# Row tiles of a two-mixer layer's statistics: loaded by group from buffers of their own, first loads and splits reordered

## The chip, the cores and the metric

One Trainium2 chip, all 8 of its NeuronCores. Every core runs the same program on its own share of the work, and no core waits for another. The metric is the device time of the slowest core in microseconds. An engine is named as the profile names it: PE (matrix products), DVE (vector), ACT (scalar functions), POOL (GpSimd), SP (here it only starts DMA transfers).

## What is computed

One layer over 2048 tokens of width 1024. The input is normalised, projected once, and feeds a stick-breaking attention (8 heads of 64) and an mLSTM (4 heads of 128); both outputs are normalised, gated, projected and added to the input.

```python
u = _rmsnorm(h, pre_norm_w[i])        # x * rsqrt(mean(x*x) + EPS) * w, token by token
proj = u @ w_in[i]                    # 1024 x 4616
sb_q, sb_k, sb_v, sb_z, ml_q, ml_k, ml_v, ml_o, ml_z, ml_i, ml_f = _split_cols(proj)
y_sb = _stick_breaking_attention(...)          # all earlier keys
qk = silu(_causal_conv(ml_q, ml_k))            # 4 taps
y_ml = _mlstm_chunkwise(...)                   # running state over the tokens
y = concat(norm(y_sb) * silu(sb_z), norm(sigmoid(ml_o) * y_ml) * silu(ml_z)) @ w_out[i]
h = h + _rmsnorm(y, post_norm_w[i])
h = h + sigmoid(h @ ple_w_gate[i] + ple_b_gate[i]) * (p[i] @ ple_w_up[i])
```

The change touches only how and when the factor 1/rms of each token (the "statistics") is made, and the order of the first loads.

## The kernel before

**Tiling.** A core answers for 256 of the 2048 tokens (queries), 16 out of each block of 128. Keys and values of all tokens are made on every core, 256 tokens (a group) at a time, 8 groups for the mLSTM and then 8 for the attention. Products in full precision are made from split operands: a value is stored as a rounded part (`_hi`) and the rest (`_lo`), and a product takes three matmuls (hi·lo, lo·hi, hi·hi). ACT rounds (`w_high` L836 for weights, `prep_high` L821 for tokens), DVE and POOL subtract (`w_low` L440: DVE pieces 0 and 1 of four, POOL pieces 2 and 3; `prep_low` L1564 on POOL; `prep_low_own` L1127 on DVE for the core's own tokens).

**The steps.** Every engine runs the same loop over steps t = -2 to T_END, and each has its own order of work inside a step. On PE a step holds one projection job (`run_job`, L607, 24 matmuls over 8 slices of depth) and what else is due. Jobs 0 to 3 (t = 0 to 3) make the queries of the attention and jobs 4 to 7 those of the mLSTM, all from the own tokens (`own_u`). The mLSTM stage begins at t = 8 = T_ML and takes 8 steps for a group. Counting a group's steps as i = 0 to 7, its jobs are values (i = 0, 1), keys (i = 2 to 5) and values again (i = 6, 7). The scores of a group come at i = 9 to 12 and its products with the values at i = 11 to 14, which is steps 1 to 4 and 3 to 6 of the next group. On DVE `ml_sum` (L1314, tile acc) adds each of these products to a running sum, and PE may not write the next one before that.

**Weights.** Tile n of 1 MB goes to slot n % 4 of `w_in` (`load_raw`, SP) after the last job that used the tile before it; W_SPLIT_AT names the step of its split. Tile 4 is first needed by job 8, tile 5 by job 10, tile 6 by job 12, tile 7 by job 14.

**Tokens.** `load_stage(n)` brings a group, columns first, into the one buffer `stage`; `prep_scale` (L1112, DVE) multiplies by 1/rms and weight, ACT and POOL split it. There are four pieces. PREP_AT[n] is the step of the first; DVE takes one a step and ACT and POOL follow one step later, except for preparation 1 (group 0), whose four pieces all fall in one step. Group g is preparation g + 1, needed by job 8 + 8g.

**Statistics.** 19 tiles of 128 token rows are loaded (`load_rows`, 512 KB each): 0 to 2 are the own tokens with a halo, 3 to 18 all tokens, two a group. ACT squares and sums one (`square_rows`, L813), POOL adds epsilon and takes the power -0.5 (L1557, L1559), PE turns the column to a row spread over all partitions (`statistics`, L617), DVE copies it out (`read_statistics`, L1103). SQUARES_AT and RSTD_AT give the steps of ACT and of POOL and PE. In the kernel before tile n is squared at t = n - 3, so all are done by t = 15, and the row of group g is made at t = 2g + 3, by t = 17. Three row buffers are shared by all tiles, and tile n waits until tile n - 3 is squared. `load_rows` for tile t + 5 stands in SP's step t.

**What sets the order.** Each engine's order is written out by hand. A waiting instruction holds back all that stands behind it on its engine, and SP's queue is one, too: its DMAs are started in program order. PE starts job j only when the result of job j - 2 is copied out (`freed`), as there are two result banks (proj).

## Time and profile before

| | |
|---|---|
| median of 3 runs | 758.24 us (755.23 to 758.52) |
| span of the profiled execution, core 7 | 757.2 us |
| the other cores' spans | 749.8 to 754.4 us |
| PE busy in the span | 675.7 us (89%) |
| DVE, ACT, POOL busy | 575.7, 385.2, 343.5 us |
| chain that ended last | PE 52%, DVE 24%, issue 12% |

A row of the profile names source line, engine, operation, output and inputs, and its duration. Idle time stands in square brackets or behind the duration, with what ended it. The granted clock of PE is given as a share of 2.4 GHz, so 0.50 is 1.2 GHz. The execution profiled took 757.2 us from first to last instruction on core 7, 1.0 us less than the median of the runs.

### The profile page before, as it was taken

How to read it: one execution, taken by the hardware profiler on the slowest of the kernel's cores; microseconds unless marked ns; L12 is line 12 of the kernel's file. 1: busy time of each engine (PE TensorE's matmuls, PEld its weight loads, DVE VectorE, ACT ScalarE, POOL GpSimd, SP SyncE). 2: the span in 40 equal slices, each digit the busy share in tenths (PEclk: the TensorE clock that was granted, in tenths of full speed). 3: DMA queues.
4: the chain of work that ended last, by engine and by line, in shares of the span. 5: the costliest groups of instructions: out<-in, count | busy, mean ns of one | idle time of the engine just before them, and what ended most of it. 6: DMA issues, size and time to landing. Idle time of an engine off the chain costs nothing.

```text
span 757.2 us, 17452 instructions; the slowest of 8 cores (749.8 to 757.2 us)
## 1 busy us (share of the span) xinstructions
PE 675.7 (89%) x4947; PEld 641.2 (85%) x4947; DVE 575.7 (76%) x1446; ACT 385.2 (51%) x885; POOL 343.5 (45%) x367
## 2 busy tenths in 40 slices
PE   0577699999898989897899999999999999998997
PEld 0476689899898989896698888898999989998997
DVE  2757768787978797879868989897776757757774
ACT  3766665353535354445435545554544536566561
POOL 1535542222222132325425768676665637755650
PEclk9989899999999999998989999999999999999999
DMA  8985620101010110133210100110101015643911
GB/s 240 280 259 149 220 85 2 57 1 58 1 57 2 57 30 30 56 108 109 65 56 1 31 28 23 35 53 6 57 1 58 4 55 170 192 128 115 321 66 57
DMA packets 48556, 62.86 MB, mean 83 GB/s; under 512 B 2896, under 2 KB 44112, under 8 KB 47824
## 3 DMA queue, kind: packets, MB, share of 16 engines
q1 hardware_dynamic: 48464, 61.75, 26.2%
q8 instruction: 44, 0.72, 0.4%
q14 instruction: 48, 0.39, 0.2%
HBM read 60.70 MB, written 1.05 MB: 82 GB/s over the span
## 4 chain that ended last, share of the span: by engine, by line
PE 52%; DVE 24%; issue 12%; ACT 4%; DMA 3%; SPq 3%; DVEq 1%; POOL 1%; ACTq 0%; POOLq 0%
PE proj L607 39%; DVE stage L1112 5%; DVE conv_out L1177 4%; PE bank L680 3%; DVE acc L1314 3%; DMA w_in<-w_tiles 2%; DVE pml L1300 2%; PE bank L708 2%; DMA stage<-x_groups 2%; PE bank L665 2%; DVE w_lo L440 1%; SPq L486 1%; PE bank L729 1%; DVE pml L1293 1%; PE bank L696 1%
## 5 line engine op out<-in xcount | busy, mean ns | idle before, releaser
L607 PE MATMUL proj<-w_hi,u_lo 128*128 128x256 f32 (+2 forms) x592 | 193.6, 327 | 2.3 <-DVE u_lo L1496 1.2
L607 PE MATMUL proj<-w_lo,u_hi 128*128 128x256 f32 (+2 forms) x592 | 186.2, 315 | 0.0
L607 PE MATMUL proj<-w_hi,u_hi 128*128 128x256 f32 (+2 forms) x592 | 186.2, 315 | 0.0
L607 PE MATMUL proj<-u_hi,w_lo 128*128 128x256 f32 x512 | 151.5, 296 | 4.5 <-DVE vml L1158 4.5
L1564 POOL TENSOR_TENSOR u_lo<-stage,u_hi 128x512 fp32r<-128x512 f32 x68 | 88.4, 1300 | 137.8 <-ACT u_hi L821 137.8
L607 PE MATMUL proj<-u_lo,w_hi 128*128 128x256 f32 x512 | 146.6, 286 | 0.0
L607 PE MATMUL proj<-u_hi,w_hi 128*128 128x256 f32 x512 | 146.4, 286 | 0.0
L607 PEld LDWEIGHTS proj<-w_hi,u_lo 128*128 128x128 f32 x592 | 117.7, 199 | 9.4 <-issue 4.5
L607 PEld LDWEIGHTS proj<-w_hi,u_hi 128*128 128x128 f32 x592 | 116.9, 197 | 5.7
L607 PEld LDWEIGHTS proj<-w_lo,u_hi 128*128 128x128 f32 x592 | 117.2, 198 | 4.5
L607 PEld LDWEIGHTS proj<-u_hi,w_lo 128*128 128x128 f32 x512 | 99.8, 195 | 5.1 <-issue 5.0
L607 PEld LDWEIGHTS proj<-u_lo,w_hi 128*128 128x128 f32 x512 | 99.7, 195 | 0.0
L607 PEld LDWEIGHTS proj<-u_hi,w_hi 128*128 128x128 f32 x512 | 99.4, 194 | 0.0
L440 POOL TENSOR_TENSOR w_lo<-w_in,w_hi 128x512 fp32r<-128x512 f32 (+1 forms) x46 | 65.2, 1438 | 55.0 <-ACT w_hi L836 55.0
L1112 DVE SCALAR_TENSOR_TENSOR stage<-stage,vec,rstd_bc 128x256 f32<-128x256 f32 (+1 forms) x144 | 85.0, 634 | 4.9 <-DMA stage<-x_groups 4.0
L1600 POOL TENSOR_TENSOR a_parts<-lb,a_parts 128x480 fp32r<-128x480 f32 (+7 forms) x64 | 54.0, 844 | 68.4 <-DVE a_parts L1359 68.4
L1177 DVE SCALAR_TENSOR_TENSOR conv_out<-conv_in,vec,conv_out 128x256 f32<-128x256 f32 x108 | 65.7, 608 | 9.7 <-ACT conv_out L908 1.4
L821 ACT CAST u_hi<-stage 128x512 fp32r<-128x512 f32 x68 | 41.7, 613 | 42.3 <-DVE stage L1112 42.1
L1593 POOL TENSOR_TENSOR sp_lo<-sp_f,sp_hi 128x480 fp32r<-128x480 f32 (+7 forms) x64 | 56.7, 886 | 7.1 <-DVE sp_hi L1340 7.1
L954 ACT ACTIVATE sp_f<-bank 128x480 f32<-128x480 f32 (+7 forms) x64 | 25.5, 399 | 61.9 <-PE bank L682 52.8
L836 ACT CAST w_hi<-w_in 128x512 fp32r<-128x512 f32 (+1 forms) x92 | 50.5, 619 | 11.6 <-DMA w_in<-w_tiles 11.6
L665 PE MATMUL bank<-vml,pml 128*128 128x130 f32 x288 | 39.0, 282 | 19.1 <-DVE acc L1314 18.7
(200 smaller groups left out, 1450.1 us busy)
## 6 DMA issues: line engine op xcount, KB each, us to landing
w_in<-w_tiles SPq DMA_DIRECT2D x46, 512.0 KB, 6.1
...
x_res<-x_own_rows SPq DMA_DIRECT2D x1, 1024.0 KB, 12.5
```

The source lines that it names most:

```text
L440: return engine.tensor_tensor(low, raw, high.bitcast(F32), ALU.subtract)
L607: mm = pe.matmul(o, stationary(a, k), moving(b, k), start=(k == 0 and i == 0), stop=(k == depth - 1 and i == 2))
L665: mm = pe.matmul(ml_av[i][:, tile, :], pml[:, kb % 2, h, a, tile * P:(tile + 1) * P], vml[g % 2][:, b, c, h, :], start=first, stop=(m == 2 ...
L680: pe.matmul(z_ps[n % 2][:, i, js], ksb[:, 2 * p + i, b * P:(b + 1) * P], q[:, 2 * p + i, js], start=(i == 0 and m == 0), stop=False, skip_ ...
L821: nc.scalar.copy(prep_target(n, 0)[:, ks, :], stage[:, ks, 0:prep_width(n)]).then_inc(S["u_hi_done"], 1)
L836: nc.scalar.copy(high, raw).then_inc(S["w_hi_done"], 1)
L954: nc.scalar.activation(sp_f[s][:, :, js], z_ps[n % 2][:, :, js], ACT.Exp).then_inc(S["e_done"], 1)
L1112: op = nc.vector.scalar_tensor_tensor(out=stage[:, k, 0:width], in0=stage[:, k, 0:width], scalar=pre_w[:, k:k + 1], in1=prep_rstd(n), op0= ...
L1177: op = nc.vector.scalar_tensor_tensor(out=dst, in0=src, scalar=conv_w[:, chunk, j:j + 1], in1=dst, op0=ALU.mult, op1=ALU.add)
L1564: nc.gpsimd.tensor_tensor(prep_target(n, 1)[:, ks, :], stage[:, ks, 0:prep_width(n)], prep_target(n, 0)[:, ks, :].bitcast(F32), ALU.subtra ...
L1593: nc.gpsimd.tensor_tensor(sp_lo[s][:, :, js], sp_f[s][:, :, js], sp_hi[s][:, :, js].bitcast(F32), ALU.subtract)\
L1600: nc.gpsimd.tensor_tensor(a_lo[s][:, :, js], lb[n % RING_LB][:, :, js], a_hi[s][:, :, js].bitcast(F32), ALU.subtract)\
```

## The change

- Row tiles have five buffers. Buffers 0 and 1 lie in memory of their own (over one that only the end of the kernel uses), buffers 2 to 4 where the row buffers lay. Tiles 0 to 4 take one each, and all later tiles alternate between 0 and 1.
- Tile pairs of group g from 2 on are loaded at the step T_ML + 8(g - 1) - 4, squared at T_ML + 8(g - 1) - 1 and the next, and their row is made at T_ML + 8(g - 1) + 1, that is step i = 1 of group g - 1. Group 0 has squares and row at t = 5, group 1 at t = 11.
- Preparation 1 moves from t = 5 to 6, 2 from 9 to 12, and 3 to 8 by one step (17, 25, ... to 18, 26, ...). Splits of weight tiles 1 to 7 move from t = -1, 0, 1, 4, 6, 8, 10 to 0, 2, 4, 7, 8, 10, 13.
- The first loads are reordered: only the identity part of the constants comes first, the own tokens come in halves, tile 2 of the rows is loaded for 64 of 128 partitions, weight tile 1 moves ahead of the small gate weights, gate bias and the rest of the constants move back, rows 3 and 4 come after weight tile 3.
- The constants' roundings on ACT move from the start to t = 9; ACT and DVE interleave the first splits in the order in which job 0 wants them. DVE waits for the gate bias before its loop. The statistics use columns 256 to 511 of one bank that they share with the gate steps, with waits for that.

```diff
-W_LOAD_AT, W_SPLIT_AT = {n: -2 for n in range(W_SLOTS)}, {0: -2, 1: -1, 2: 0, 3: 1}
+W_LOAD_AT, W_SPLIT_AT = {n: -2 for n in range(W_SLOTS)}, {0: -2, 1: 0, 2: 2, 3: 4, 4: 7, 5: 8, 6: 10, 7: 13}
...
-PREP_AT = {0: -2, 1: 5}
-for _n in range(2, len(PREPS)):
-    PREP_AT[_n] = T_ML + 8 * (_n - 2) + 1
+PREP_AT = {0: -2, 1: 6, 2: 12}
+for _n in range(3, len(PREPS)):
+    PREP_AT[_n] = T_ML + 8 * (_n - 2) + (2 if _n <= GROUPS else 1)
...
-SQUARES_AT = {n: max(-2, n - 3) if n >= 3 else -2 for n in range(STAT_TILES)}
-RSTD_AT = [-2, -2] + [2 * c + 3 for c in range(GROUPS)]
-ROW_BUFS = 3
+SQUARES_AT = {n: -2 for n in range(3)}
+for _g in range(GROUPS):
+    for _i in range(2):
+        SQUARES_AT[3 + 2 * _g + _i] = (5, 11)[_g] if _g < 2 else T_ML + 8 * (_g - 1) - 1 + _i
+RSTD_AT = [-2, -2, 5, 11] + [T_ML + 8 * (g - 1) + 1 for g in range(2, GROUPS)]
+ROWS_AT = {T_ML + 8 * (g - 1) - 4: g for g in range(2, GROUPS)}
+ROW_BUFS, EARLY_ROWS = 5, 5
+def row_buffer(n):
+    return n if n < EARLY_ROWS else (n - EARLY_ROWS) % 2
...
         def load_rows(n):
-            until(sp, S["squares_done"], n - ROW_BUFS + 1)
-            sp.dma_start(x_in[n % ROW_BUFS][:], stat_source(n)).then_inc(rows_loaded[n % ROW_BUFS], 16)
+            if n >= EARLY_ROWS:
+                sp.wait_ge(S["squares_done"], n - 1 if n >= EARLY_ROWS + 2 else n - EARLY_ROWS + 1)
+            rows = slice(0, P if n != 2 else BLOCKS * HALO)
+            sp.dma_start(x_in[row_buffer(n)][rows, :], stat_source(n)[rows, :]).then_inc(rows_loaded[row_buffer(n)], 16)
...
-        for n in range(2, len(PREPS)):
-            stage_at.setdefault(PREP_AT[n - 1] + (3 if n == 2 else PREP_PIECES), []).append(n)
-        sp.dma_start(cst[:], consts).then_inc(S["const_loaded"], 16)
-        load_rows(0)
-        load_rows(1)
+        stage_at = {7: [2]}
+        for n in range(3, len(PREPS)):
+            stage_at.setdefault(PREP_AT[n - 1] + PREP_PIECES, []).append(n)
+        sp.dma_start(cst[:, 0:P], consts[:, 0:P]).then_inc(S["ident_loaded"], 16)
+        for n in range(3):
+            load_rows(n)
         sp.dma_start(vec[:], vectors).then_inc(S["vec_loaded"], 16)
-        sp.dma_start(bias_if[:], gate_bias.broadcast_to([P, GATES])).then_inc(S["vec_loaded"], 16)
-        load_rows(2)
-        load_stage(0)
+        load_own(0)
+        load_own(1)
         load_raw(0)
+        load_raw(1)
+        sp.dma_start(cst[:, P:], consts[:, P:]).then_inc(S["const_loaded"], 16)
+        load_raw(2)
+        sp.dma_start(bias_if[:], gate_bias.broadcast_to([P, GATES])).then_inc(S["bias_if_loaded"], 16)
         sp.dma_start(w_in[:, w_slot(W_MLV), :, WC:], w_gates.rearrange("p (k n) -> p k n", k=KT)).then_inc(S["gates_loaded"], 16)
-        load_raw(1)
+        load_raw(3)
         load_rows(3)
-        load_raw(2)
         load_rows(4)
-        load_raw(3)
+        load_stage(1)
...
-            if t == 0:
-                load_stage(1)
-            if t >= 0 and t + 5 < STAT_TILES:
-                load_rows(t + 5)
+            if t == 6:
+                load_rows(5)
+                load_rows(6)
+            if t in ROWS_AT:
+                load_rows(3 + 2 * ROWS_AT[t])
+                load_rows(4 + 2 * ROWS_AT[t])
...
         def statistics(c):
-            until(pe, S["stat_read"], c - 1)
+            until(pe, S["stat_read"], c)
+            until(pe, S["picks_done"], c - 3)
...
-        act.wait_ge(S["const_loaded"], 16)
...
+        act.wait_ge(S["pool_ready"], 1)
         for n in range(3):
             square_rows(n)
-        w_high(0)
-        for piece in range(PREP_PIECES):
-            prep_high(0, piece)
-        act.wait_ge(S["vec_loaded"], 32)
+        prep_high(0, 0)
+        prep_high(0, 1)
+        w_high(0, range(0, 2))
+        prep_high(0, 2)
+        prep_high(0, 3)
+        w_high(0, range(2, 4))
+        act.wait_ge(S["vec_loaded"], 16)
         for t in range(-1, T_END):
+            if t == T_ML + 1:
+                constants()
...
-        dve.wait_ge(S["const_loaded"], 16)
-        dve.wait_ge(S["vec_loaded"], 32)
         for c in range(2):
             read_statistics(c)
-        for piece in range(PREP_PIECES):
-            prep_scale(0, piece)
-        for piece in range(PREP_PIECES):
-            prep_low_own(piece)
-            if piece < W_PIECES // 2:
-                w_low(0, piece)
+        dve.wait_ge(S["vec_loaded"], 16)
+        prep_scale(0, 0)
+        prep_scale(0, 1)
+        prep_low_own(0)
+        prep_scale(0, 2)
+        prep_low_own(1)
+        w_low(0, 0)
+        prep_scale(0, 3)
+        prep_low_own(2)
+        w_low(0, 1)
+        prep_low_own(3)
+        dve.wait_ge(S["bias_if_loaded"], 16)
```

## Rows read from the trace of the kernel before

**Rows 1.** Busy time in stretches; columns per engine, then PEclk, DMA share, GB/s.
```profile
0.00:25.00 25.00, 1.75 (x6) 1.14 (x7) 7.82 (x14) 11.96 (x24) 6.09 (x15) 1.00 0.89 245
75.00:100.00 25.00, 17.82 (x125) 17.05 (x123) 18.32 (x40) 18.22 (x38) 12.68 (x13) 0.86 0.59 192
100.00:125.00 25.00, 24.35 (x200) 23.72 (x201) 19.70 (x69) 14.01 (x35) 9.69 (x12) 1.00 0.15 46
```

**Rows 2.** What PE waited for in 0 to 110 us: total, times, longest.
```profile
PE bank L617 <- POOL rstd_col L1559: 17.6, 6, 11.6
PE proj L607 <- DVE w_lo L440: 10.6, 1, 10.6
PE proj L607 <- DVE q_lo L1145: 6.2, 2, 3.6
```

**Rows 3.** Timeline of ACT: transfers that it waited for at the start.
```profile
11.04 1.06 ACT L813 ACTIVATE x_in<-x_in 128x1024 f32<-128x1024 f32 x1 [0.77 <-DMA x_in<-x_own_rows]
18.12 1.14 ACT L836 CAST w_hi<-w_in 128x512 fp32r<-128x512 f32 x2 [5.94 <-DMA w_in<-w_tiles]
34.63 1.14 ACT L836 CAST w_hi<-w_in 128x512 fp32r<-128x512 f32 x2 [1.16 <-DMA w_in<-w_tiles]
```

**Rows 4.** Timeline of PE: starts of jobs 0, 2, 3, 8 and step 17.
```profile
24.36 0.55 PE L607 MATMUL proj<-own_u,w_lo 128*128 128x256 f32 x1 [10.57 <-DVE w_lo L440]
35.77 0.36 PE L607 MATMUL proj<-own_u,w_lo 128*128 128x256 f32 x1 [2.55 <-DVE q_lo L1145]
42.48 0.55 PE L607 MATMUL proj<-own_u,w_lo 128*128 128x256 f32 x1 [3.61 <-DVE q_lo L1145]
71.62 0.36 PE L607 MATMUL proj<-w_hi,u_lo 128*128 128x264 f32 x1
110.41 0.28 PE L647 MATMUL bank<-mq_hi,kml 128*128 128x256 f32 x1
```

**Rows 5.** Chain of waits: a job (24 matmuls) at either clock.
```profile
87.15 5.46 PE proj L607 x24
100.74 3.06 PE proj L607 x24
```

**Rows 6.** Timeline of DVE: preparation 1, and later pieces of preparations.
```profile
56.60 6.31 DVE L1112 SCALAR_TENSOR_TENSOR stage<-stage,vec,rstd_bc 128x256 f32<-128x256 f32 x8
230.54 0.87 DVE L1112 SCALAR_TENSOR_TENSOR stage<-stage,vec,rstd_bc 128x256 f32<-128x256 f32 x2
118.48 0.41 DVE L1103 COPY rstd_bc<-bank 128x256 f32<-128x256 f32 x1
```

**Rows 7.** Timeline of POOL: splits and the pair of statistics.
```profile
51.46 3.08 POOL L440 TENSOR_TENSOR w_lo<-w_in,w_hi 128x528 fp32r<-128x528 f32 x2 [11.16 <-ACT w_hi L836]
63.77 1.27 POOL L1564 TENSOR_TENSOR u_lo<-stage,u_hi 128x512 fp32r<-128x512 f32 x1 [1.13 <-ACT u_hi L821]
104.88 0.70 POOL L1559 TENSOR_TENSOR rstd_col<-mean_sq,minus_half 128x2 f32<-128x2 f32 x1
257.84 0.74 POOL L1573 TENSOR_TENSOR kml<-conv_out,kml 128x256 fp32r<-128x256 f32 x1 [4.11 <-DVE kml L1192]
```

**Rows 8.** Timeline of ACT: step 11, first of job 10's copy, and square.
```profile
86.83 0.20 ACT L859 ACTIVATE conv_in<-cst 128x3 f32<-128x3 f32 x1
89.96 1.04 ACT L813 ACTIVATE x_in<-x_in 128x1024 f32<-128x1024 f32 x1
```

**Rows 9.** What PE waited for in 223 to 259 us, one group.
```profile
PE bank L665 <- DVE acc L1314: 2.4, 2, 1.2
```

**Rows 10.** Timeline of DVE and ACT in groups, steps 1 to 3.
```profile
116.36 0.19 DVE L1294 TENSOR_TENSOR pml<-p_diag,pml 128x32 fp32r<-128x32 f32 x1
228.86 1.21 DVE L1294 TENSOR_TENSOR pml<-p_diag,pml 128x32 fp32r<-128x32 f32 x1
257.22 0.37 ACT L868 CAST vml<-proj 128x256 fp32r<-128x256 f32 x1 [2.99 <-PE proj L607]
259.62 0.42 DVE L1257 TENSOR_TENSOR picks<-exps,cst 128x256 f32<-128x256 f32 x1 [0.88 <-ACT exps L924]
```

80 lines of the change are left out of this document (50 added, 30 removed).

## The prediction

> **What bounds the kernel now.** I read the busy time in stretches first. From 100 us on PE is busy nearly all the time (24.35 of 25 us), but before that it is not: 1.75 us in the first 25 and 17.82 between 75 and 100, while the DMA engines stand at 0.89 and 0.59 of their time [rows 1]. So the first 110 us and the rest have different limits. The list of PE's waits in 0 to 110 us names them: 17.6 us for statistics (11.6 of it the very first wait), 10.6 for the first split, 6.2 for DVE's copy-out of a query job [rows 2]. The timeline shows what stands behind. ACT idles until weight tiles land, at 18.12 and as late as 34.63 us [rows 3]. Jobs start at 24.36 (0), 35.77 (2), 42.48 (3) and 71.62 (8), and the mark I use below, the first score of step 17, right behind job 16, comes at 110.41 [rows 4]. A wait costs twice: job 11, after 3.6 us of idle, took 5.46 us where a job at full clock takes 3.06 [rows 5], so 2.4 us more. Job 3 (3.61 us idle) began with the same 0.55 us matmul, job 2 after 2.55 us with one of 0.36 [rows 4]. I count 2.4 us for idle times as long as these two, and nothing for one as short as job 2's.
>
> In the mLSTM stage DVE sets the pace for part of each group: PE waits 2.4 us a group for the running sum (acc), in two waits of 1.2 [rows 9].
>
> **The transfers.** The first 25 us moved 245 GB/s [rows 1]. Adding up what SP has queued ahead of an item and comparing with when ACT or DVE got it (1.94 MB at 11.04, 4.3 MB around 19.8, raw tile 3's first half, 8.0 MB, at 34.63 [rows 3]) gives an estimate for landing: 5 us + (queued MB - 0.2) / 0.268. In the new order (own halves, tiles 0, 1, constants, 2, bias, gate weights, 3, rows 3 and 4, group 0) it gives the own tokens at 11.2 and 13.6, weight tile 0 at 16.4 and 18.2, tile 1 at 22, tile 2 at 27.3, tile 3 at 31, rows 4 at 35 and group 0 at 39 us. 12 of the 16 row tiles of 0.52 MB, 6.3 MB or about 23 us of transfer at that rate, leave the front. From step 4 on no transfer is late any more, and engines and their order set the front.
>
> **The front, step by step.** Own rows: tile 2 has half the bytes and comes ahead of vectors and bias, and the constants' five roundings are no longer ahead of the squares. The second row of statistics is out at 12.5 us. DVE then alternates scale (0.95 us a piece) and subtraction as the halves come. Weight tile 0 at 16.4 is the last thing for the first slices, so job 0 starts at 17.9 instead of 24.36, but its last slices need POOL's two subtractions (3.1 us [rows 7]) and it ends at 24.6.
> A new wait: DVE stands for the gate bias before its loop, and the bias is queued behind tile 2, so until about 27.3 us. Behind it on DVE are its half of tile 1's split (1.4) and the copy-out of job 0 (1.7), for which PE's job 2 waits: it starts at 30.5, against 35.77. If the bias landed at once, job 2 would start about 1.5 us earlier. Jobs 3 to 5 follow with waits under 0.5 us, job 6 at 46.5 because group 0's squares and row now fall in one step, t = 5 (2 squares 2.4, POOL's pair 1.3, PE ready 1.5 us before). Preparation 1 begins when that row is out and DVE's taps are through, 48.7; its scale took 6.3 us with POOL beside it [rows 6] and POOL's last subtraction ended 8.4 us after its start [rows 7], so 57.1. Then ACT rounds tile 4 (until 59.3) and POOL subtracts its pieces, 3.08 us [rows 7], begun at 58.8: job 8 starts at 62.0, against 71.62. PE has idled over 8 us by then, so job 8 runs at the lower clock, 5.9 us. At its end (67.9 against 74.8) the change is 6.9 us ahead. The old front then loses 1.5 us to the row at t = 9 and 3.6 + 2.4 at job 11, which waits for a DVE that stands for group 1's transfer. In the new order group 1's tokens are there by 63, so jobs 9 to 11 run without a wait.
>
> Three waits are new behind that, and each follows from the order inside a step.
> (a) t = 11. ACT copies job 10 out and loads the table for the gate's exponential (3.2 us from the copy's start to the square, 86.83 to 89.96 [rows 8]), squares two tiles (2.4), POOL makes its pair (1.3, of which the power 0.70 [rows 7]) and PE turns it: 7.1 us after the end of job 10, while job 11 takes 3.1. Idle 4.0, then 2.4 for the clock. Job 12 starts at 81.7 (before: 92.9) and ends at 87.1.
> (b) t = 13 to 14. Tile 7 is rounded only after the copy-out of job 12 (1.4 + 0.4 for a silu), 2.2 for four casts and 2.5 for POOL: job 14 at 6.1 us after job 12, idle 2.8, no clock. It starts at 93.2.
> (c) t = 16. Preparation 2's last piece stands on ACT behind the copy-out of job 15 (0.45) and the square of tile 8 (1.2), then 0.6 for its own cast and 1.27 for POOL [rows 7]: 3.8 us after job 15, all of it idle, and the clock may follow. Job 16 starts at 103.5 against 107.3.
> So step 17's mark comes at 106.6 at full clock, 108.9 if job 16 runs slow. Against 110.41 that is 3.8 or 1.5, and I take 2.7 us from the front. Of the 9.6 us by which job 8 starts earlier, most is given back by the clock there and at (a), (b) and (c).
>
> **The mLSTM stage.** What leaves the front arrives here, at groups 1 to 6: two squares (2.4 us of ACT), POOL's pair, two PE transposes and a DVE copy of 0.41 a group [rows 6]. ACT's squares fall in steps 7 and 0, where it idles 2.99 us before the next copy [rows 10], so nothing. POOL's pair starts behind the key subtraction of 257.84 (0.74 us [rows 7]), runs to 259.9, and PE ends job i = 1 at 260.4; margin 0.5. It lies in DVE's own wait for the exponentials, which ends at 259.62 [rows 10]. The transposes (0.3) delay PE ahead of a wait for DVE that is 2.4 long [rows 9], so nothing. DVE paces these steps, and there a piece of preparation (0.87 [rows 6]) leaves step 1 for step 5, behind both sums that PE waits for. The copy of 0.41 enters at step 2. In group 1 the old order has that copy too. So 0.87 + 5 x 0.46 = 3.2 us less waiting. Bounds: nothing, if ACT's or PE's own chain is next at once; 3.2 plus some clock time, if shorter waits keep the clock up in the groups. I take 2.8.
> The two engines share something: DVE's subtraction at 228.86 took 1.21 us while POOL subtracted, against 0.19 at 116.36 with POOL idle [rows 10]. The Trainium skill (SBUF — State Buffer, Who interferes with whom) states that a DVE instruction with two inputs in SBUF is blocked fully by a GpSimd instruction that reads SBUF, whichever comes first. By that rule each moved POOL pair could hold DVE for 0.7 us, 4 us in six groups, and the sum would be a gain of 1.5 in place of 5.5; the trace puts the pair into DVE's wait, so I leave it out of the sum.
>
> Sum: 2.7 + 2.8 = 5.5 us off the profiled 757.2, so 751.7. The median of the runs is 1.0 higher than the span, 758.24, which gives 752.7 us. The attention stage and the end are untouched.
>
> **Rivals.**
> (1) The clock stays up. (a), (c) and job 8 each carry 2.4 us only for idle times of 3.8 us and more; if the waits in (a) and (c) come out 2.4 us shorter because ACT is ahead of PE there, the clock's part of (a) goes too: 2.4 + 2.4 + 2.4 = 7.2 off the 108.9 or 106.6, and the mark comes near 101. For it: ACT is busy under three quarters of the front. Against: the copy-out at the head of each ACT step ties it to PE. Gain about 9.5 + 2.8, 12: 746 us.
> (2) The front gives all back: idle time (b) also lowers the clock (2.4), (c) does, and DVE's relief in the groups is used up by ACT's chain. Gain 0 to 1: 757.5 us. That covers also the case that the row transfers were hidden, against which stand 0.89 DMA share and ACT's waits [rows 1, 3].
> (3) Slower. POOL's pair in the groups is pushed past DVE's ten small operations of step 1, to 262.5 instead of 258.6, so that the row is ready at 263.8 and PE waits 3.4 us in each of six groups. Of that the old wait of 2.4 absorbs only what DVE doesn't lose as well: 1.5 to 2 a group remain, 10 us in all, less the 5.5: 762.5 us. It decides once the pair is over 0.5 us late (its margin) plus the 1.5 that cancel the gain. For it: a DVE operation and POOL's do hold each other up, 1.21 for 0.19 [rows 10]. Against: in the old step 17 the pair ran at the same place and PE found it ready.
>
> **Chances.** Forecast 0.50, rival (1) 0.17, (2) 0.23, (3) 0.10. The range holds the forecast's own bounds (front 1.5 to 3.8, groups 0 to 5, some 749 to 757), (1) and (2): 745 to 759. A difference of 0.5%, 3.8 us, is about what a measurement of this kernel can tell from none. Faster by more: 0.43 of the forecast's half and all of (1), 0.60. Within: the rest of the forecast's half and nearly all of (2), 0.29. Slower: 0.11.
>
> **What the new profile would show.** First weight matmul at 17.9 and job 2 at 30.5 after a DVE wait that ends with the bias; no wait of ACT for a weight tile after 30 us; job 8 near 62 behind POOL's w_lo; PE idle 4.0 for the row at t = 11, 2.8 for w_lo at job 14, 3.8 for u_lo at job 16; the mark of step 17 at 106.6 to 108.9; PE's wait for acc near 2.0 a group. The prediction is wrong if a transfer is still late after 40 us, if the mark is below 104, or if PE waits for rstd_col in the groups.

## The result, and the profile after it

The changed kernel is slower: 762.1 us in the median of 5 runs (761.17 to 766.71) against 758.24. The ratio, measured side by side, is 1.0074, with a 95% interval of 1.0054 to 1.0095. So 0.74% was lost, 3.9 us between the medians, where 5.5 us were to be won, and the time lies above the range of 745 to 759. Here and below a median takes in every execution and a ratio only those in which neither half of the chip ran at a lower clock.

The profile of the changed kernel has the same load on every engine within 5 us; the time is in PE's idle stretches. The head of its page (core 3):

```profile
span 760.5 us, 17471 instructions; the slowest of 8 cores (753.0 to 760.5 us)
PE 671.6 (88%) x4947; PEld 637.8 (84%) x4947; DVE 575.7 (76%) x1446; ACT 386.2 (51%) x885; POOL 343.0 (45%) x368
```

PE's waits over the whole span (total, times, longest):

```profile
PE bank L647 <- POOL rstd_col L1609: 17.7, 3, 12.3
PE bank L697 <- DVE acc L1360: 12.3, 9, 3.9
PE proj L636 <- POOL w_lo L462: 11.2, 3, 7.8
PE bank L664 <- DVE cm_row L1257: 10.0, 6, 1.8
PE proj L636 <- DVE w_lo L462: 6.3, 2, 5.7
PE proj L636 <- POOL u_lo L1614: 3.4, 1, 3.4
```

In the kernel before, statistics and the first split stand in [rows 2], and the running sum, over the whole span, so:

```profile
PE bank L665 <- DVE acc L1314: 18.7, 14, 4.0
```

The first split is waited for less (6.3 in place of 10.6), the running sum less (12.3 in place of 18.7). The row of statistics costs as much in three waits as in six before. New are 11.2 us for POOL's weight splits, 3.4 for its last token split, and 10.0 us for cm_row, the running maximum of the gates, in six waits: one in each mLSTM group from 1 to 6.

**One core isn't the chip.** To see where time goes on all cores I read four marks from the PE timeline of each: the first matmul of job 0, the first score of step 17 (the mark of the prediction), the first matmul of the last group's gate step, and the end. These are means over the 8 cores, in us, and they add up to the mean span:

| kernel | job 0 | mark of step 17 | from there to the last gate step | from there to the end | mean span |
|---|---|---|---|---|---|
| before | 24.1 | 108.0 | 231.2 | 413.6 | 752.9 |
| after | 19.6 | 112.9 | 233.3 | 411.5 | 757.7 |

The front lost 4.9 us though job 0 starts 4.5 earlier, the groups lost 2.1, and the rest won 2.1. Each row of such a table is one execution. The mean span alone lies between 755.9 and 757.7 us in the five executions of the changed kernel, so a difference of 1 us between two rows says little. The table also shows a fault of my reference: core 7, the one profiled, passes the mark at 110.41 [rows 4], 2.4 us after the mean. The profile shows the core that was slowest in that execution, here partly because it was late at just this mark.

The starts of single jobs, again as means over the cores, show where the front was lost:

| kernel | job 0 | job 2 | job 8 | job 11 | job 13 | job 15 | job 16 | mark |
|---|---|---|---|---|---|---|---|---|
| before | 24.1 | 36.3 | 69.8 | 85.2 | 93.4 | 101.5 | 104.9 | 108.0 |
| after | 19.6 | 30.5 | 63.8 | 76.3 | 88.7 | 100.2 | 108.1 | 112.9 |

At job 11 the new front is 8.9 us ahead; from there to the mark it loses 13.8.

**The front.** What transfers cost is as forecast. No row of ACT waits for a weight tile from 30 us to the end of the front, and between 75 and 100 us the DMA engines stand at 0.13 in place of 0.59 [rows 1]; PE is no busier for it. Stretches of core 3, columns as in [rows 1]:

```profile
0.00:25.00 25.00, 5.40 (x20) 4.27 (x21) 8.73 (x16) 11.80 (x19) 5.99 (x17) 1.00 0.88 245
75.00:100.00 25.00, 17.78 (x111) 17.04 (x110) 15.13 (x27) 14.32 (x30) 8.81 (x9) 0.80 0.13 43
100.00:125.00 25.00, 20.42 (x152) 19.85 (x152) 16.68 (x61) 10.87 (x24) 7.88 (x10) 0.86 0.25 85
```

PE has 20.42 us of work in the last of them where it had 24.35, at a granted clock of 0.86 where it was 1.00. The PE timeline names what stands ahead of each late job: job 0, job 2, job 8, the row of group 1, job 14, the broadcast of the gates (picks), and job 16:

```profile
19.80 0.55 PE L636 MATMUL proj<-own_u,w_lo 128*128 128x256 f32 x1 [5.67 <-DVE w_lo L462]
...
30.79 0.36 PE L636 MATMUL proj<-own_u,w_lo 128*128 128x256 f32 x1 [0.92 <-DVE q_lo L1189]
...
63.23 0.56 PE L636 MATMUL proj<-w_hi,u_lo 128*128 128x264 f32 x1 [7.82 <-POOL w_lo L462]
...
82.57 0.66 PE L647 MATMUL bank<-cst,rstd_col 128*128 128x128 f32 x2 [4.08 <-POOL rstd_col L1609]
...
94.90 0.36 PE L636 MATMUL proj<-w_hi,u_lo 128*128 128x256 f32 x1 [3.14 <-POOL w_lo L462]
...
103.85 0.70 PE L667 MATMUL bank<-picks,cst 128*128 128x272 f32 x2 [1.17 <-DVE picks L1272]
...
107.95 0.56 PE L636 MATMUL proj<-w_hi,u_lo 128*128 128x264 f32 x1 [3.40 <-POOL u_lo L1614]
```

The waits at job 8, the row, job 14 and job 16 are the four that were forecast, and at nearly their sizes (over 8, 4.0, 2.8 and 3.8). Each is followed by slow matmuls. Three shorter waits were not forecast: 2.21 us ahead of job 4, 1.10 ahead of job 10, and the 1.17 for picks. The chain of waits has job 12 behind the second and job 16 behind the last:

```profile
83.23 5.25 PE proj L636 x24
...
107.95 5.06 PE proj L636 x23
```

against 3.06 at full clock [rows 5]. The chain counts job 12 only from the end of the row's two matmuls; its own first matmul starts at 83.02, so it takes 5.46 us, 2.4 more. Job 14 takes 4.60, 1.5 more. It begins at full clock, and then the granted clock is 0.50 in this stretch (columns as above):

```profile
95.50:98.70 3.20, 3.20 (x17) 3.20 (x17) 2.99 (x7) 1.00 (x2) 1.46 (x2) 0.50 0.01 3
```

**The same wait costs another price on another core.** Idle time of PE ahead of a job, and the time that the job took from its first matmul to the end of its last, in us, on each core:

| core | 0 | 1 | 2 | 3 | 4 | 5 | 6 | 7 |
|---|---|---|---|---|---|---|---|---|
| before: idle ahead of job 11 | 1.99 | 3.69 | 2.11 | 3.48 | 1.90 | 3.61 | 3.40 | 3.62 |
| job 11 | 4.59 | 4.27 | 4.59 | 3.08 | 4.59 | 5.46 | 5.46 | 5.46 |
| after: idle ahead of job 12 (row) | 4.04 | 4.08 | 4.07 | 4.08 | 4.07 | 4.04 | 4.05 | 4.08 |
| job 12 | 4.59 | 4.60 | 5.46 | 5.46 | 4.50 | 4.18 | 5.46 | 4.36 |
| after: idle ahead of job 14 | 3.23 | 3.24 | 3.10 | 3.14 | 3.27 | 3.24 | 3.04 | 3.25 |
| job 14 | 4.34 | 5.46 | 4.60 | 4.60 | 5.46 | 5.46 | 4.60 | 5.46 |

One wait of 4.0 to 4.1 us made job 12 longer by 1.1 to 1.5 us on five cores and by 2.4 on three, and a wait of 3.48 made job 11 of the kernel before no longer on core 3, while one of 1.90 cost 1.5 on core 4. Here are these last two, each with its granted clock in the job:

```profile
86.31 0.36 PE L607 MATMUL proj<-u_hi,w_lo 128*128 128x256 f32 x1 [3.48 <-DVE vml L1158]
86.50:89.50 3.00, 2.88 (x24) 2.68 (x23) 2.89 (x5) 2.73 (x6) 2.72 (x3) 1.00 0.06 25
```
```profile
84.60 0.36 PE L607 MATMUL proj<-u_hi,w_lo 128*128 128x256 f32 x1 [1.90 <-DVE vml L1158]
85.40:88.60 3.20, 3.20 (x17) 3.20 (x16) 3.09 (x6) 3.08 (x7) 2.11 (x3) 0.50 0.01 5
```

The prediction charged 2.4 us or nothing by the length of the idle time, from the rows of core 7 alone.

**A group of the mLSTM stage.** DVE's timeline of core 3 in a group, around the maximum of the gates, after the change:

```profile
250.21 0.87 DVE L1156 SCALAR_TENSOR_TENSOR stage<-stage,vec,rstd_bc 128x256 f32<-128x256 f32 x2
251.00 1.12 DVE L1360 SCALAR_TENSOR_TENSOR acc<-acc,scal,bank 128x130 f32<-128x130 f32 x4
252.04 0.27 DVE L1255 COPY a_row<-bank 8x128 f32<-8x128 f32 x1
252.49 1.04 DVE L1257 TENSOR_TENSOR_SCAN cm_row<-a_row 8x128 f32<-8x128 f32 x1 [0.17 <-DVE a_row L1255]
```

and the same place of the kernel before:

```profile
247.20 1.13 DVE L1314 SCALAR_TENSOR_TENSOR acc<-acc,scal,bank 128x130 f32<-128x130 f32 x4
248.24 0.27 DVE L1211 COPY a_row<-bank 8x128 f32<-8x128 f32 x1
248.68 0.41 DVE L1213 TENSOR_TENSOR_SCAN cm_row<-a_row 8x128 f32<-8x128 f32 x1 [0.17 <-DVE a_row L1211]
```

The last piece of the preparation (0.87 us) now stands ahead of the sum, of the copy and of the scan for the maximum. And the scan took 1.04 us where it took 0.41, because the split of the piece before runs on POOL just then, and PE waits:

```profile
251.99 1.26 POOL L1614 TENSOR_TENSOR u_lo<-stage,u_hi 128x512 fp32r<-128x512 f32 x1 [2.57 <-ACT u_hi L854]
```
```profile
253.67 0.20 PE L664 MATMUL bank<-cst,cm_row 8*128 8x8 f32 x1 [1.69 <-DVE cm_row L1257]
```

0.87 and 0.63 are 1.5 us a group more, and PE waits about as much more for it (10.0 us in six groups on core 3, 0.4 on core 7 before). This holds in groups 1 to 4. In groups 5 and 6 the scan is back at 0.41 on every core: it starts 0.02 us ahead of the split, and now the split is the one that takes long, 2.12 us in place of 1.26. In group 5, DVE and POOL:

```profile
286.93 0.41 DVE L1257 TENSOR_TENSOR_SCAN cm_row<-a_row 8x128 f32<-8x128 f32 x1 [0.17 <-DVE a_row L1255]
286.95 2.12 POOL L1614 TENSOR_TENSOR u_lo<-stage,u_hi 128x512 fp32r<-128x512 f32 x1 [2.70 <-ACT u_hi L854]
```

PE waits 1.83 and 1.65 us there, as long as in the others, with only the piece ahead of the scan; what makes up the rest wasn't followed. The pair of statistics, which I had feared, was on time. POOL makes it here, and PE waits for no row in the groups:

```profile
262.32 0.70 POOL L1609 TENSOR_TENSOR rstd_col<-mean_sq,minus_half 128x2 f32<-128x2 f32 x1
```

### The profile page after: what moved, and what is told of

Read it like the earlier page. It is cut to its first block, busy times and chain, and to the rows that moved or that the text cites. A ratio compares the mean times of both kernels' runs of the same rounds, so it can differ in the third digit from the quotient of the medians.

```text
span 760.5 us, 17471 instructions; the slowest of 8 cores (753.0 to 760.5 us)
## 1 busy us (share of the span) xinstructions
PE 671.6 (88%) x4947; PEld 637.8 (84%) x4947; DVE 575.7 (76%) x1446; ACT 386.2 (51%) x885; POOL 343.0 (45%) x368
## 4 chain that ended last, share of the span: by engine, by line
PE 45%; DVE 29%; issue 15%; ACT 4%; DMA 3%; DVEq 2%; POOL 1%; SPq 1%; ACTq 0%; POOLq 0%
PE proj L636 34%; DVE conv_out L1221 6%; DVE stage L1156 5%; DMA w_in<-w_tiles 3%; PE bank L713 3%; DVE acc L1360 3%; PE bank L741 2%; DVE pml L1346 2%; DVE w_lo L462 2%; PE bank L762 1%; DVE pml L1339 1%; PE bank L729 1%; PE bank L730 1%; PE bank L758 1%; DVE lb L1396 1%
## 5 line engine op out<-in xcount | busy, mean ns | idle before, releaser
L1614 POOL TENSOR_TENSOR u_lo<-stage,u_hi 128x512 fp32r<-128x512 f32 x68 | 90.6, 1334 | 147.9 <-ACT u_hi L854 147.9
L1221 DVE SCALAR_TENSOR_TENSOR conv_out<-conv_in,vec,conv_out 128x256 f32<-128x256 f32 x108 | 69.2, 641 | 8.1 <-ACT conv_out L941 0.5
L854 ACT CAST u_hi<-stage 128x512 fp32r<-128x512 f32 x68 | 41.7, 613 | 24.7 <-DVE stage L1156 24.4
L697 PE MATMUL bank<-vml,pml 128*128 128x130 f32 x288 | 37.3, 275 | 12.3 <-DVE acc L1360 12.3
```

Of the source, the lines that this page charges most:

```text
L697: mm = pe.matmul(ml_av[i][:, tile, :], pml[:, kb % 2, h, a, tile * P:(tile + 1) * P], vml[g % 2][:, b, c, h, :], start=first, stop=(m == 2 ...
L854: nc.scalar.copy(prep_target(n, 0)[:, ks, :], stage[:, ks, 0:prep_width(n)]).then_inc(S["u_hi_done"], 1)
L1221: op = nc.vector.scalar_tensor_tensor(out=dst, in0=src, scalar=conv_w[:, chunk, j:j + 1], in1=dst, op0=ALU.mult, op1=ALU.add)
L1614: nc.gpsimd.tensor_tensor(prep_target(n, 1)[:, ks, :], stage[:, ks, 0:prep_width(n)], prep_target(n, 0)[:, ks, :].bitcast(F32), ALU.subtra ...
```

## Experiments

The marks are those of the table above, means over the cores:

| kernel | job 0 | mark | to the last gate step | to the end | mean span |
|---|---|---|---|---|---|
| a_prep1 | 19.7 | 112.5 | 230.7 | 413.4 | 756.6 |
| b_prep2 | 24.4 | 108.8 | 233.6 | 412.3 | 754.7 |
| a_sq9 | 19.4 | 107.3 | 233.9 | 412.3 | 753.4 |
| a_w12 | 19.4 | 110.0 | 233.1 | 413.2 | 756.4 |
| a_pieces | 19.6 | 112.3 | 234.0 | 412.4 | 758.6 |
| c_loads | 19.8 | 110.0 | 231.4 | 412.4 | 753.9 |
| a_bias | 20.2 | 114.0 | 233.3 | 411.1 | 758.5 |
| a_best | 20.1 | 103.5 | 230.9 | 413.8 | 748.2 |
| a_best2 | 19.3 | 100.3 | 230.3 | 412.5 | 743.0 |
| a_best3 | 19.9 | 100.7 | 229.8 | 411.9 | 742.4 |
| a_table | 19.7 | 112.8 | 235.4 | 413.1 | 761.3 |

How far one execution can be trusted shows in a_table, which does the work of the changed kernel from job 0 on and still differs from it by 2.1 us in the groups and 1.6 behind them.

A kernel whose name begins with a is the changed one with an edit; b and c are the kernel before with one part of the change.

**The groups: preparations one step earlier (a_prep1).** Preparations 4 to 8 go back to the step of the kernel before; for that the squares, loads and rows of groups 3 to 7 also come a step earlier.

```diff
-    PREP_AT[_n] = T_ML + 8 * (_n - 2) + (2 if _n <= GROUPS else 1)
+    PREP_AT[_n] = T_ML + 8 * (_n - 2) + (2 if _n == 3 else 1)
...
-        SQUARES_AT[3 + 2 * _g + _i] = (5, 11)[_g] if _g < 2 else T_ML + 8 * (_g - 1) - 1 + _i
-RSTD_AT = [-2, -2, 5, 11] + [T_ML + 8 * (g - 1) + 1 for g in range(2, GROUPS)]
+        SQUARES_AT[3 + 2 * _g + _i] = (5, 11)[_g] if _g < 2 else T_ML + 8 * (_g - 1) - 1 - (_g > 2) + _i
+RSTD_AT = [-2, -2, 5, 11] + [T_ML + 8 * (g - 1) + (g == 2) for g in range(2, GROUPS)]
-ROWS_AT = {T_ML + 8 * (g - 1) - 4: g for g in range(2, GROUPS)}
+ROWS_AT = {T_ML + 8 * (g - 1) - 4 - (g > 2): g for g in range(2, GROUPS)}
```

> The changed kernel, with the pieces of preparation 4 to 8 back at steps 1 to 4 of a group (as before the change) and, so that their row is there in time, loads, squares, POOL's pair and PE's row of groups 3 to 7 one step earlier (squares in steps 6 and 7, row in step 0). The statistics stay in the mLSTM stage. Marks are medians over the 8 cores: first score of step 17 (before 107.4, changed 112.2) and from there to the gate step of the last group (before 231.3, changed 233.4). Theory (the piece of preparation in step 5 stands ahead of the running sum and of the gate's maxima, for which PE then waits 1.7 us a group): the waits of PE for cm_row fall from 10 us to under 2 us, the stretch comes to 231 or less, the mark at step 17 stays at 112, and the time falls by 1 to 3 us. Rival (squares, POOL's pair, transposes and copy are what slows the groups): the stretch stays at 233 or more although cm_row is no longer late.

761.54 us, ratio 1.0047 [1.003, 1.0063]. The stretch of the groups fell from 233.3 to 230.7 and the mark stayed, so this shift is what the groups lost by. The time hardly followed: 0.6 us under the changed kernel's median, where 1 to 3 were expected, as the stretch behind the groups came out 1.9 longer. With the pieces in their old place the moved statistics neither cost nor win: 230.7 is the 231.2 of before.

**The same from the other side (b_prep2).** The kernel before, with the shift alone; all its statistics stay where they were.

```diff
-    PREP_AT[_n] = T_ML + 8 * (_n - 2) + 1
+    PREP_AT[_n] = T_ML + 8 * (_n - 2) + (2 if 3 <= _n <= GROUPS else 1)
```

> The kernel before with one edit: preparations 3 to 8 one step later (steps 2 to 5 of a group in place of 1 to 4), all statistics where they were. Theory (that shift alone puts a piece ahead of the running sum and the gate's maxima): PE waits for cm_row about 1.7 us a group, the stretch from step 17 to the last group's gate step grows from 231.3 to 233, the time by about 2 us, though nothing else is in the groups. Rival (the moved statistics cost it): the stretch stays at 231.3 or falls.

760.09 us, ratio 1.002 [0.999, 1.005], which alone is no difference. The stretch says more: 233.6 against 231.2. Here are the scans on core 0 in 120 to 330 us, first of b_prep2, then of the kernel before (lowest, median and highest in ns), and what waited for them:

```profile
L1213 DVE TENSOR_TENSOR_SCAN cm_row<-a_row x6: 412/1038/1042, 134.2 to 313.0; 8x128 f32<-8x128 f32 x6
...
  PE bank L631: 10.1, 6
```
```profile
L1213 DVE TENSOR_TENSOR_SCAN cm_row<-a_row x6: 411/411/414, 136.0 to 313.2; 8x128 f32<-8x128 f32 x6
...
  PE bank L631: 1.3, 3
```

In a_prep1 the scan is at 412 ns again, and PE's waits for it on core 0 are 3.2 us. In return b_prep2 waits 5.6 us for acc in this stretch, where the kernel before waits 12.3. So the shift gives 6.7 and takes 8.8, 2.1 net, and the stretch grew by 2.4. The rival, that the moved statistics did it, has fallen: they haven't moved here. The table above says the same: with the shift (changed kernel, b_prep2, a_sq9, a_w12, a_pieces, a_bias, a_table) the stretch is 233.1 to 235.4, without it (before, a_prep1, c_loads and the three of the end) 229.8 to 231.4. The stretch behind the groups doesn't separate so: 411.1 to 413.2 with the shift, 411.9 to 413.8 without.

**The wait at t = 11 (a_sq9).** Group 1's squares at t = 9 and 10 in place of both at 11.

```diff
-        SQUARES_AT[3 + 2 * _g + _i] = (5, 11)[_g] if _g < 2 else T_ML + 8 * (_g - 1) - 1 + _i
+        SQUARES_AT[3 + 2 * _g + _i] = (5, 9 + _i)[_g] if _g < 2 else T_ML + 8 * (_g - 1) - 1 + _i
```

> The changed kernel, with the squares of group 1's two tiles at t = 9 and 10 in place of both at 11. Theory (the wait of 4.1 us for the row at t = 11 is two squares behind the gate's exponential on ACT, and the lower clock of job 12 follows from it): PE's wait at t = 11 falls to about 1.6 us, job 12 runs at full clock, the mark of step 17 moves from 112.2 to 107 and the time falls by 5 us. Rival (ACT is the bound through these steps and the wait only moves to jobs 10, 14 or 16): the mark stays above 110. Rival (first loads): the mark stays at 112.

758.89 us, ratio 1.0019 [1.0002, 1.0035], and the mark at 107.3 from 112.9. PE timeline of core 0: the row, and the next wait.

```profile
78.94 0.40 PE L647 MATMUL bank<-cst,rstd_col 128*128 128x128 f32 x2 [0.82 <-POOL rstd_col L1609]
88.90 0.55 PE L636 MATMUL proj<-w_hi,u_lo 128*128 128x256 f32 x1 [3.25 <-POOL w_lo L462]
```

The wait is 3.3 us shorter, the mark 5.6 earlier. In the mean of the cores job 12 starts 4.0 us earlier and job 13 5.8: the other 1.8 is the slow clock of job 12, which takes 3.1 us on every core now. This one edit takes back at the mark all that the front had lost. In time it is worth less, 3.2 us between the medians (762.1 and 758.89) where 5 were expected.

**Job 14's split one step earlier (a_w12).**

```diff
-W_LOAD_AT, W_SPLIT_AT = {n: -2 for n in range(W_SLOTS)}, {0: -2, 1: 0, 2: 2, 3: 4, 4: 7, 5: 8, 6: 10, 7: 13}
+W_LOAD_AT, W_SPLIT_AT = {n: -2 for n in range(W_SLOTS)}, {0: -2, 1: 0, 2: 2, 3: 4, 4: 7, 5: 8, 6: 10, 7: 12}
```

> The changed kernel, with the split of weight tile 7 at t = 12 in place of 13. Theory: the wait of job 14 for POOL's w_lo, 3.1 us, and the slow clock of job 14 (1.4 us) go; ACT has 2.2 us more to do at t = 12, where it waits anyway. Mark of step 17 from 112.2 to 108, time down by 4 us. Rival (the last wait, of job 16 for u_lo, takes it up, as ACT and DVE are no earlier at t = 16): the mark falls by less than 1.5 us.

760.96 us, ratio 1.0032 [1.0016, 1.0049], mark at 110.0, 2.9 earlier. On core 0 job 14 starts without a wait, where it had waited 3.23, and takes 3.09 us, and the gate step ahead of job 15 waits 0.65 for cm_row:

```profile
90.57 0.36 PE L636 MATMUL proj<-w_hi,u_lo 128*128 128x256 f32 x1
...
94.31 0.20 PE L664 MATMUL bank<-cst,cm_row 8*128 8x8 f32 x1 [0.65 <-DVE cm_row L1257]
```

Both sizes missed: 4 us were expected at the mark and 4 in time, and the medians differ by 1.1. In the mean job 15 starts 4.0 us earlier and job 16 3.3; its wait of 3.41 for the token split and its slow clock (5.3 to 5.6 us on every core) are still there.

**The last piece with the third (a_pieces).** Preparation 2's fourth piece is made in the step of its third on DVE, ACT and POOL, to free job 16.

```diff
+def piece_step(n, piece):
+    return min(piece, 2) if n == 2 else piece
...
-                    if n > 0 and at + (piece if n > 1 else 0) == t:
+                    if n > 0 and at + (piece_step(n, piece) if n > 1 else 0) == t:
...  the same on ACT and POOL, with + 1
```

> The changed kernel, with the last piece of preparation 2 (group 1) on DVE at t = 14 together with the third, and on ACT and POOL at t = 15, in place of 15 and 16. Theory: job 16 no longer waits 3.4 us for u_lo behind the copy of job 15 and a square, and runs at full clock (2 us): the mark of step 17 moves from 112.2 to 107.5, time down by 5 us. Rival (DVE's own work up to t = 15 is late anyhow, as PE's new wait of 1.2 us for picks at job 16 shows): PE then waits for DVE instead and the mark falls by less than 2.5 us.

763.77 us, ratio 1.007 [1.0044, 1.0096], mark at 112.3 (112.9). Job 16 waits no more, but PE waits one place earlier. DVE of core 0, and the PE row behind it:

```profile
105.89 1.24 DVE L1276 TENSOR_SCALAR picks<-nb_col,cst 128x8 f32<-128x8 f32 x1
...
107.25 1.23 DVE L1276 TENSOR_SCALAR picks<-cm_col,cst 128x8 f32<-128x8 f32 x1
```
```profile
108.62 1.25 PE L671 MATMUL bank<-picks,cst 128*128 128x272 f32 x2 [3.96 <-DVE picks L1276]
```

DVE has one piece more (four operations in 1.66 us for two in 0.87) and two small picks at 1.24 and 1.23 us beside POOL's splits, in place of 0.22 each in the changed kernel: the wait changed its name and nearly kept its size. My theory fell and the rival was right.

**The first loads alone (c_loads).** The kernel before with the new buffers, the new order of the first loads and of the first splits; all steps of squares, rows, preparations and splits as before. The wait for the gate bias and the late constants come with it. Part of the edit:

```diff
-        sp.dma_start(cst[:], consts).then_inc(S["const_loaded"], 16)
-        load_rows(0)
-        load_rows(1)
+        sp.dma_start(cst[:, 0:P], consts[:, 0:P]).then_inc(S["ident_loaded"], 16)
+        for n in range(3):
+            load_rows(n)
...
-            if t == 0:
-                load_stage(1)
```

> Only the first loads, the first splits' order, the five row buffers and the late constants of the change, on the old schedule: splits, preparations, squares and rows in the steps they had before, one row tile loaded a step. Theory (the new schedule of steps is what loses in the front, the loads gain a little): job 0 starts near 19.6 as in the changed kernel, the mark of step 17 comes at 104 to 107, below 107.4 of before, since the row tiles still fill the transfers and ACT waits for row tile 3 at t = 0, now behind all weight tiles; time 755 to 758. Rival (the first loads and the wait for the gate bias lose): mark at 109 or later.

760.59 us, ratio 1.0043 [1.0022, 1.0063]; job 0 at 19.8, mark at 110.0 against 108.0. My theory missed; the mark is where the rival put it, but for another reason. ACT's timeline on core 1:

```profile
35.44 1.06 ACT L837 ACTIVATE x_in<-x_in 128x1024 f32<-128x1024 f32 x1 [6.77 <-DMA x_in<-x_rows]
```

and PE's job 2, behind the copy-out that ACT makes after this square:

```profile
40.33 0.55 PE L628 MATMUL proj<-own_u,w_lo 128*128 128x256 f32 x1 [9.89 <-DVE q_lo L1180]
```

Row tile 3 is now queued behind all four weight tiles, and the old schedule still wants its square at t = 0. The cores bear it out. On five of them job 2 starts at 39.2 to 40.8 (35.8 to 36.7 before) and the mark is at 109.2 to 113.9; on cores 0, 3 and 6 it starts at 36.0 to 36.3 and the mark at 107.1 to 108.2, in their mean 107.5 for 107.7 before. So the loads' order loses by itself on the old schedule. That the later squares of the change are what it needs is argued: the changed kernel has both, with job 2 at 30.5.

**The bias wait (a_bias).** The gate bias is loaded right behind the vectors.

```diff
         sp.dma_start(vec[:], vectors).then_inc(S["vec_loaded"], 16)
+        sp.dma_start(bias_if[:], gate_bias.broadcast_to([P, GATES])).then_inc(S["bias_if_loaded"], 16)
...
         load_raw(2)
-        sp.dma_start(bias_if[:], gate_bias.broadcast_to([P, GATES])).then_inc(S["bias_if_loaded"], 16)
```

> The changed kernel with the gate bias loaded right behind the vectors. Theory: DVE no longer stands before its loop, job 2 starts 1 to 2 us earlier, but the row of group 0 at t = 5 and the preparation behind it are set by later steps, so job 8 comes at most 1.5 us earlier and the mark of step 17 stays within 1.5 us of 112.2. Rival (the bias wait carries the front): the mark falls by 3 us or more.

766.15 us in 2 runs without an interval. The mark is at 114.0, not earlier. In the changed kernel the wait ends at 26.46, forecast for about 27.3:

```profile
26.46 2.19 DVE L462 TENSOR_TENSOR w_lo<-w_in,w_hi 128x512 fp32r<-128x512 f32 x2 [3.81 <-DMA bias_if<-gate_bias]
```

but job 2 comes no earlier when it goes (31.7 for 30.5 in the mean of the cores, with job 0 at 20.2 for 19.6). In the changed kernel PE waits only 0.92 us ahead of job 2, since job 1 ran until then.

**A table load ahead of the first wait (a_table).** Job 0 came 1.9 us later than forecast, and ACT's first row shows a load of its function table that starts only when the first row tile has landed:

```profile
7.11 1.28 ACT L846 ACT_TABLE_LOAD   x1 [7.11 <-DMA x_in<-x_own_rows]
```

The edit gives ACT a square of one column before that wait.

```diff
-        act.wait_ge(S["pool_ready"], 1)
+        act.wait_ge(S["pool_ready"], 3)
+        nc.scalar.activation(post_ss[:, 0, 0:1], minus_half[:, 0:1], ACT.Square)
```

> The changed kernel with only that early Square. Theory: job 0 at 18.5 in place of 19.6 (this is the part of my late start of job 0, forecast at 17.9, that the table load makes), job 8 up to 1 us earlier. Rival (landing of weight tile 0 sets job 0): job 0 stays at 19.6.

766.71 us, one run; job 0 at 19.7, as without, and the theory that the load sets it fell. What is late is the weight tile. In the changed kernel its first half is there at 17.74 (ACT, core 3), where my estimate of the landing had 16.4:

```profile
17.74 1.14 ACT L869 CAST w_hi<-w_in 128x512 fp32r<-128x512 f32 x2 [0.35 <-DMA w_in<-w_tiles]
```

**Together (a_best, a_best2, a_best3).** The first has a_prep1's edit and:

```diff
-W_LOAD_AT, W_SPLIT_AT = {n: -2 for n in range(W_SLOTS)}, {0: -2, 1: 0, 2: 2, 3: 4, 4: 7, 5: 8, 6: 10, 7: 13}
+W_LOAD_AT, W_SPLIT_AT = {n: -2 for n in range(W_SLOTS)}, {0: -2, 1: 0, 2: 2, 3: 4, 4: 6, 5: 8, 6: 10, 7: 12}
-PREP_AT = {0: -2, 1: 6, 2: 12}
+PREP_AT = {0: -2, 1: 6, 2: 11}
-        SQUARES_AT[3 + 2 * _g + _i] = (5, 11)[_g] if _g < 2 else T_ML + 8 * (_g - 1) - 1 + _i
-RSTD_AT = [-2, -2, 5, 11] + [T_ML + 8 * (g - 1) + 1 for g in range(2, GROUPS)]
+        SQUARES_AT[3 + 2 * _g + _i] = (4 + _i, 8 + _i)[_g] if _g < 2 else T_ML + 8 * (_g - 1) - 1 - (_g > 2) + _i
+RSTD_AT = [-2, -2, 5, 10] + [T_ML + 8 * (g - 1) + (g == 2) for g in range(2, GROUPS)]
```

> The changed kernel with its steps put so that each wait found in it has its work done one step or more ahead: squares of group 0 at t = 4 and 5, of group 1 at 8 and 9 with its row at 10, preparation 2 from t = 11, weight tile 4 split at 6 and tile 7 at 12, preparations 4 to 8 at steps 1 to 4 as before the change, with squares, pair and row of groups 3 to 7 one step earlier. Theory (the loss is the order of steps alone, the moved row tiles and the new first loads are worth having): PE's wait ahead of job 8 falls from 7.8 to 3.5 us, those at t = 11, job 14 and job 16 go (4.1, 3.2, 3.4, each with a slow job behind it), the mark of step 17 comes near 96 (before the change 107.4, changed 112.2), the stretch to the last group's gate step near 231, and the time to 746 us, 12 below before. Rival (each wait gives way to the next, as it did for the last piece of preparation 2): mark at 104 or later, time 753 or more.

752.75 us, ratio 0.9943 [0.9921, 0.9965]; the mark at 103.5, not at 96, and only just short of the rival's 104 and 753. Two places kept it late, on core 0: job 8, and a gate step behind it.

```profile
63.77 0.56 PE L636 MATMUL proj<-w_hi,u_lo 128*128 128x264 f32 x1 [7.45 <-POOL u_lo L1614]
...
89.73 0.37 PE L661 MATMUL bank<-cst,a_col 128*8 128x128 f32 x1 [4.82 <-DVE a_col L1250]
```

Both lie behind DVE's three taps of the convolution, which ran beside POOL's split of a weight tile. DVE, then POOL, at both places:

```profile
51.71 3.61 DVE L1221 SCALAR_TENSOR_TENSOR conv_out<-conv_in,vec,conv_out 128x256 f32<-128x256 f32 x3
...
84.12 4.32 DVE L1221 SCALAR_TENSOR_TENSOR conv_out<-conv_in,vec,conv_out 128x256 f32<-128x256 f32 x3
```
```profile
51.58 2.87 POOL L462 TENSOR_TENSOR w_lo<-w_in,w_hi 128x528 fp32r<-128x528 f32 x2 [3.23 <-ACT w_hi L869]
...
83.99 2.77 POOL L462 TENSOR_TENSOR w_lo<-w_in,w_hi 128x512 fp32r<-128x512 f32 x2 [6.01 <-ACT w_hi L869]
```

The three taps took 1.67 us at 46.11, before that split. The second kernel therefore moves the splits of tiles 4, 6 and 7 on to steps 5, 9 and 11, away from these taps, and squares both tiles of group 0 at t = 4:

```diff
-W_LOAD_AT, W_SPLIT_AT = {n: -2 for n in range(W_SLOTS)}, {0: -2, 1: 0, 2: 2, 3: 4, 4: 6, 5: 8, 6: 10, 7: 12}
+W_LOAD_AT, W_SPLIT_AT = {n: -2 for n in range(W_SLOTS)}, {0: -2, 1: 0, 2: 2, 3: 4, 4: 5, 5: 8, 6: 9, 7: 11}
-        SQUARES_AT[3 + 2 * _g + _i] = (4 + _i, 8 + _i)[_g] if _g < 2 else T_ML + 8 * (_g - 1) - 1 - (_g > 2) + _i
+        SQUARES_AT[3 + 2 * _g + _i] = (4, 8 + _i)[_g] if _g < 2 else T_ML + 8 * (_g - 1) - 1 - (_g > 2) + _i
```

> As a_best, with POOL's weight subtractions moved to where DVE waits anyway: both squares of group 0 at t = 4, weight tile 4 split at t = 5, tile 6 at 9, tile 7 at 11. In a_best the split of tile 4 at t = 6 only made DVE's taps and scale of the same step longer (taps 3.61 us beside POOL's subtraction, 1.66 alone), and those of tile 7 at t = 12 the taps of t = 12 (4.32 us), so that job 8 still waited 7.45 us and PE waited 4.8 us for a_col at job 14. Theory (DVE and POOL hold each other up when both read SBUF, so a POOL subtraction is only off the path where DVE is idle): job 8's wait falls from 7.5 to 4 us, the wait for a_col to under 2, the mark of step 17 from 103.6 to 98, the time to 748 us. Rival (the order of ACT's work, not POOL beside DVE, holds job 8): its wait stays over 6.5 us and the mark over 102.

750.14 us, ratio 0.9902 [0.988, 0.9924]; the mark at 100.3. The wait for a_col is gone, but job 8 still waits 6.47 (4 expected), so there neither the theory nor the rival (over 6.5, mark over 102) is decided, and a row is waited for again, 2.25 us. The long taps are not gone (3.61 and 3.54 us on core 0, beside the moved splits), they only stand where less hangs on them. The third is the second with a_table's edit.

> a_best2 with one small Square on ACT ahead of the wait for the first row tile, so that the table is loaded before the rows are there (in the changed kernel the table load, 1.28 us, stands behind that wait at 7.11). Theory: job 0 starts 1.3 us earlier (19.0 for 20.3), and up to 1.3 us of it reaches the mark of step 17. Rival (group 0's transfers or DVE set the pace after job 1): no change at the mark.

747.86 us, ratio 0.9872 [0.985, 0.9894], the best of the study and 10.0 us under the 757.91 of the kernel before beside it. It isn't shown to beat a_best2: the two intervals meet, the mark (100.7 against 100.3) and job 0 are no earlier, and a_table's edit brought nothing alone.

## Why the prediction was wrong

By its own steps, with what the traces and runs put in their place:

- **The transfers leave the front.** Right. No transfer is late in the front after 30 us.
- **Job 0 at 17.9.** 19.80 on core 3, 19.6 in the mean: 1.9 or 1.7 late. It isn't the table load (a_table). 1.3 us of it is the landing of weight tile 0, 17.74 for 16.4; in the other 0.6 DVE is still at the own tokens and starts its half of the split only at 18.96.
- **Job 2 at 30.5 behind the bias.** 30.79, but for another reason: the wait for the bias ended 0.8 us before its time and cost under 1 us of PE, and without it job 2 is no earlier (a_bias).
- **Job 8 at 62.0 after over 8 us idle.** 63.23 after 7.82. The step "Jobs 3 to 5 follow with waits under 0.5 us" failed: PE idles 2.21 us ahead of job 4, and job 6 starts at 48.13, not 46.5.
- **(a), (b), (c).** Idle 4.0, 2.8 and 3.8 forecast; 4.08, 3.14 and 3.40 measured. a_sq9 and a_w12 take away the first two, and the mark moves by 5.6 and 2.9, so these waits are the cause at the mark. What failed is the price of the clock. Behind (b) it stood as "idle 2.8, no clock"; the idle time came out 3.14, and job 14 took 1.5 us more than at full clock on core 3, 1.9 in the mean and 2.4 on four cores. Behind (a) it stood as 2.4, right on core 3, but 1.8 in the mean. I charged all or nothing by the length of the idle time, from core 7; the other cores of the same trace contradict it, with 3.48 us that cost nothing and 1.90 that cost 1.5. So every such term needed a range from nothing to 2.4.
- **No other wait.** "Jobs 9 to 11 run without a wait" failed by 1.10 us ahead of job 10, and a wait of 1.17 for picks came ahead of job 16.
- **The mark at 107.7, 2.7 ahead.** It is 112.97 on core 3. Against my own forecast, job 8 adds 1.2, the stretch to job 14 another 0.5, job 14's clock and picks 2.7, job 16's clock, of which I had taken half, most of 0.8: 5.3 in all. The remaining 2.4 of the miss is the reference: I compared a schedule worked out for any core with the 110.41 of the one core that was slowest. Against the mean of 108.0 the same forecast would have read as a gain of 0.3. So two terms of the sum failed in the front, the clock and picks behind (b) and the reference, and the trace of before held the clock's price and the reference: the other seven cores were there to read.
- **The groups, 2.8 gained.** This step failed with its sign: "a piece of preparation leaves step 1 for step 5, behind both sums that PE waits for". The half about step 1 held, as PE's waits for acc fell. But in step 5 the piece stands ahead of the maximum of the gates, which I hadn't looked for, since before the change PE waited for it only 1.3 us in a whole stretch. It costs 0.87 for the piece and, in four groups of six, 0.63 for the scan beside POOL's split: 10.0 us of waits for cm_row against 6.4 us less for acc, and 2.1 lost in the stretch (a_prep1: 2.6 back; b_prep2: 2.4 lost).
- **What the two engines share.** I weighed the rule only for the pair of statistics, and rightly left that out: no scan or small operation was pushed, no row was late. It bit at the piece that the change moved. The Trainium skill (SBUF — State Buffer, Who interferes with whom) has it that a DVE instruction with two inputs in SBUF contends with a GpSimd instruction that reads SBUF. The traces agree: the scan, whose two inputs are both a_row, is 0.41 alone and 1.04 beside a split, the taps 1.67 and up to 4.32. The prediction's wording, that DVE is the one blocked "whichever comes first", is too strong. The same section calls the shared ports an exclusive lock, and here too the order decides: behind a split that had begun 0.50 us before, the scan took 1.04, and 0.02 us ahead of one it took 0.41 and the split 2.12 (all eight cores of the changed kernel show both).
- **The attention stage and the end, untouched.** They came out 2.1 us shorter. The experiments don't say by what: this stretch varies between 411.1 and 413.8 over all kernels, and by 1.6 between a_table and the changed kernel, so part or all of it can be the execution. It stays open.

Front 7.6 (5.2 and 2.4), groups 4.9, less the 2.1 of the rest: about 10.4 us lie between a gain of 5.5 and a mean span that grew by 4.8. Of the rivals, (2), all given back, named the front's mechanism, clock behind (b) and (c). It stopped at zero, as it too took 110.41 for the start. Rival (3) had the right side and, by chance, nearly the right time, 762.5; its mechanism didn't occur.
